# Differential attention: the two softmax maps are combined in one VectorE instruction, and the division by Z0 moves into the RMS norm

## The chip, the cores and the metric

The kernel runs on one core of a Trainium2 chip. The metric is the device time of one execution in microseconds (us); lower is better. The core's engines run side by side and wait for one another through semaphores: TensorE (PE, its weight loads as PEld), VectorE (DVE), ScalarE (ACT), GpSimd (POOL), and SyncE (SP), which here only starts DMAs.

## What is computed

Two layers of a hybrid network; each has a long convolution, a differential attention, and a pooling mixer. The change lies in the attention alone:

```python
s = jnp.einsum('bqhcd,bkhcd->bhcqk', qblk, kf) * scale
pr = jax.nn.softmax(s, axis=-1)
w = pr[:, :, 0] - lam * pr[:, :, 1]          # two maps per head
o = jnp.einsum('bhqk,bkhe->bqhe', w, vf)
...
o = rms_norm(o, p['subln_g']) * (1.0 - lam_init)   # over the head's 128 values
```

There are 4 heads per layer, 1024 latent queries over 1280 keys, and 128 prompt queries over 128 keys.

## The kernel before

Everything is in 32 bits. `build` runs the phases of a layer one after the other; `attention` is one of them, and runs twice. It goes head by head. A head has nine units of 128 queries: units 0 to 7 are latent queries (1280 keys), unit 8 is the prompt (128 keys). There are 4 heads in each of 2 layers, so 72 units, 8 of which are prompt units. The order on every engine is written out by hand, in the function `body` of each engine; the unit loop in it runs over `u` from 1, and works on three units at once: the scores of unit `u + 1`, the scaling of unit `u`, and the turning of unit `u - 1`.

- PE multiplies queries with keys into PSUM, once for each map (`scores`, c = 0 and 1).
- DVE takes the row's maximum (`maximum`, L1840), ACT the exponential with its sum over the row (`softmax`, L1683): map 0 goes to `prob0`, map 1 to `prob1`, the sums Z0 and Z1 to `total`.
- `scales` on DVE (L1843 to L1855) makes 1/Z0 and lam/Z1 from `total` (L1850, L1851), and scales `prob0` by 1/Z0 (L1854). `lam` already has its minus sign.
- `second_map` on ACT (L1690) scales `prob1` by lam/Z1.
- `combine` on POOL (L1778) adds the two; its semaphore `w` releases PE.
- PE turns the combined weights in three fills (`turn`, fills 0, 1, 2 of 4, 4 and 2 blocks); after each, ACT rounds what came out to the high part (`high`, L1699), and DVE makes the low part (`low`, L1860). The next fill waits for that, since all fills use one PSUM bank.
- Two units make a group; when a group is turned, PE multiplies it with the values (`with_v`, L1587). Group g is worked on during units 2g + 3 and 2g + 4.
- The RMS norm of a group: ACT squares (`take`), PE sums, DVE adds EPS (`means`), POOL takes the root (`inverse_root`), PE spreads it, DVE applies it (`scale`, L1876).

Once in a head POOL makes the low part of the values (`vl`, L1788), after ACT has rounded them (`vh`, L1733, at the end of unit 2's pass), and the low part of the next head's keys (`rest_of_keys`, L1761), after ACT has rounded those (`split_keys`, in unit 7's pass).

Of the kernel before, what the change touches and what calls it, by code (L numbers as in the profile page):

```python
# [8 lines left out]
ALU = mybir.AluOpType  # L9
ACT = mybir.ActivationFunctionType  # L10
# [1383 lines left out]
def attention(nc, A, O, l, ps, pr, ident, ones, qk, vrows, mix, hh, hl, h_keep):  # L1394
# [13 lines left out]
    with phase(nc, "attn") as ph:  # L1408
# [14 lines left out]
        wl = ph.sb("wl", [P, 2, KT, G * P], F32R)  # L1423
        nmax = ph.sb("nmax", [P, 2])
        total = ph.sb("total", [P, 2, 2])
        rinv = ph.sb("rinv", [P, 2])
        lam = ph.sb("lam", [P, 4])
        gain = ph.sb("gain", [P, 1])
        nk = ph.sb("nk", [P, P])
# [4 lines left out]
        power = ph.sb("power", [P, 1])  # L1434
        y = ph.sb("y", [P, G * P])
        names = ("lam", "lps", "lexp", "q", "v", "ctr", "kh", "kc", "kl", "kl1", "qh", "ql", "ql1", "cl", "vh", "vl", "nk", "nkst",
                 "hin", "s", "max", "exp", "rp", "t0", "t1", "w", "tr", "wh", "wl", "pv", "o", "sum", "mean", "rt", "bc", "y",
                 "st", "dve")
        S = {n: ph.sem(n) for n in names}
        fills = {u: [(a, min(4, n // P - a)) for a in range(0, n // P, 4)] for u, _, _, n in UNITS}  # L1440
# [13 lines left out]
        def area(width):  # L1454
            return ps[:, 7, 0:width]
# [19 lines left out]
        with nc.Block() as block:  # L1475
# [179 lines left out]
            @block.scalar  # L1655
            def _(act):
                act.sem_inc(S["exp"], 2)
                act.wait_ge(S["lps"], 1)
                nc.scalar.activation(lam[:, 2:4], ps[:, 6, 0:2], ACT.Exp).then_inc(S["lexp"], 1)

                def split_keys(h):
                    act.wait_ge(S["q"], NLOAD * (h + 1))

                    if not first(h):
                        act.wait_ge(S["s"], NX * h)
                    nc.scalar.copy(kh[:, :, 0:TS], kraw[:, :, 0:TS]).then_inc(S["kh"], 1)
                    nc.scalar.copy(kh[:, :, KEYS:NKEY], kraw[:, :, TS:NT]).then_inc(S["kh"], 1)
                    act.wait_ge(S["ctr"], h + 1)
                    nc.scalar.copy(kh[:, :, TS:KEYS], keys_turned).then_inc(S["kc"], 1)

                    if not first(h):
                        act.wait_ge(S["nkst"], 16 * h)
                    nc.scalar.copy(nk[:], new_turned).then_inc(S["nk"], 1)

                def softmax(h, u, c):
                    n = UNITS[u][3]
                    act.wait_ge(S["max"], NX * h + 2 * u + c + 1)


                    if c == 1 and u != 1 and not (u == 0 and first(h)):  # L1680
                        act.wait_ge(S["w"], NU * h + max(0, u - 1))
                    dst = prob1[:, u % 2] if c else prob0[:, u % 3]
                    nc.scalar.activation(dst[:, 0:n], flat[:, 1536 * c:1536 * c + n], ACT.Exp,  # L1683
                                         bias=nmax[:, c:c + 1], accum_out=total[:, u % 2, c:c + 1]
                                         ).then_inc(S["exp"], 1)

                def second_map(h, u):
                    n = UNITS[u][3]
                    act.wait_ge(S["rp"], NU * h + u + 1)
                    nc.scalar.activation(prob1[:, u % 2, 0:n], prob1[:, u % 2, 0:n], ACT.Copy, scale=rinv[:, 1:2]  # L1690
                                         ).then_inc(S["t1"], 1)

                def high(h, u, f):
                    act.wait_ge(S["tr"], f_all * h + F_OF[u] + f + 1)
                    at, cnt = fills[u][f]
                    if f == 0 and u % G == 0 and u != G:

                        act.wait_ge(S["pv"], NPV * h + max(0, u // G - 1) + 1)
                    nc.scalar.copy(weights(wh, u, at, cnt),  # L1699
                                   ps[:, 6, 0:cnt * P].rearrange("p (k c) -> p k c", c=P)  # L1700
                                   ).then_inc(S["wh"], 1)

                def take(h, g):

                    act.wait_ge(S["pv"], NPV * h + g + 2)
                    act.wait_ge(S["y"], NPV * h + g + 1)
                    width = group(g)[1]
                    nc.scalar.copy(og[:, 0:width], area(width))
                    nc.scalar.activation(sq[:, 0:width], area(width), ACT.Square).then_inc(S["o"], 1)

                def body(h, last):
                    for u in range(1, NU + 1):
                        if u >= 1:
                            high(h, u - 1, 0)
                        if u < NU:
                            second_map(h, u)
                        if u + 1 < NU:
                            softmax(h, u + 1, 0)
                        if u - 3 in LAST:
                            take(h, LAST[u - 3])  # L1720
                        if u >= 1 and len(fills[u - 1]) > 1:
                            high(h, u - 1, 1)
                        if u + 1 < NU:
                            softmax(h, u + 1, 1)
                        if u == NU - 2 and not last:
                            split_keys(h + 1)
                        if u >= 1 and len(fills[u - 1]) > 2:
                            high(h, u - 1, 2)
                        if u == 2:

                            act.wait_ge(S["v"], 48 * h + 48)
                            act.wait_ge(S["pv"], NPV * h + 1)
                            nc.scalar.copy(vh[:], vraw).then_inc(S["vh"], 1)  # L1733
                    if not last:
                        for c in range(2):
                            softmax(h + 1, 0, c)
                    take(h, NPV - 2)
                    if not last:
                        second_map(h + 1, 0)
                        for c in range(2):  # L1740
                            softmax(h + 1, 1, c)
                    take(h, NPV - 1)

                split_keys(0)

                act.wait_ge(S["v"], 48)
                act.dma_start(hh[:].bitcast(F32), h_keep[0]).then_inc(S["hin"], 16)
                act.dma_start(hl[:].bitcast(F32), h_keep[1]).then_inc(S["hin"], 16)
                for u in range(2):
                    for c in range(2):  # L1750
                        softmax(0, u, c)
                    if u == 0:
                        second_map(0, 0)
                heads(act, body)

            @block.gpsimd
            def _(pool):
# [12 lines left out]
                    pool.tensor_tensor(root[:, 0:n], mean[:, 0:n], power[:].to_broadcast([P, n]),  # L1770
                                       ALU.pow).then_inc(S["rt"], 1)

                def combine(h, u):

                    n = UNITS[u][3]
                    pool.wait_ge(S["t0"], NU * h + u + 1)
                    pool.wait_ge(S["t1"], NU * h + u + 1)
                    pool.tensor_tensor(prob0[:, u % 3, 0:n], prob0[:, u % 3, 0:n], prob1[:, u % 2, 0:n], ALU.add  # L1778
                                       ).then_inc(S["w"], 1)

                def body(h, last):
                    for u in range(1, NU + 1):
                        if u < NU:
                            combine(h, u)
                        if u == 2:

                            pool.wait_ge(S["vh"], h + 1)
# [3 lines left out]
                        if u == NU - 2 and not last:  # L1791
                            rest_of_keys(h + 1)
                    inverse_root(h, NPV - 2)
                    if not last:
                        combine(h + 1, 0)
                    inverse_root(h, NPV - 1)

                rest_of_keys(0)
                combine(0, 0)
                heads(pool, body)  # L1800

            @block.vector
            def _(dve):
# [39 lines left out]
                def scales(h, u):  # L1843

                    dve.wait_ge(S["exp"], NX * h + 2 * u + 4)

                    if u:
                        dve.wait_ge(S["t0"], NU * h + u)
                        dve.wait_ge(S["t1"], NU * h + u)
                    chain(dve.reciprocal(rinv[:], total[:, u % 2]))  # L1850
                    chain(dve.tensor_tensor(rinv[:, 1:2], rinv[:, 1:2], lam[:, 3:4], ALU.mult))  # L1851
                    dve.sem_inc(S["rp"], 1)
                    n = UNITS[u][3]
                    dve.tensor_scalar(prob0[:, u % 3, 0:n], prob0[:, u % 3, 0:n], rinv[:, 0:1], None, ALU.mult  # L1854
                                      ).then_inc(S["t0"], 1)  # L1855

                def low(h, u, f):
                    dve.wait_ge(S["wh"], f_all * h + F_OF[u] + f + 1)
# [6 lines left out]
                def means(h, g):  # L1865
                    dve.wait_ge(S["sum"], NPV * h + g + 1)
                    n = group(g)[1] // P
                    dve.tensor_scalar(mean[:, 0:n], area(n), 1.0 / DV, EPS, ALU.mult, ALU.add
                                      ).then_inc(S["mean"], 1)

                def scale(h, g):

# [46 lines left out]
                for c in range(2):  # L1919
                    maximum(0, 1, c)  # L1920
                with dve.Fori(0, HEADS - 1) as h:
                    with chain.loop(h, HEADS - 1, per=2 * NU):
                        body(h, False)
                body(HEADS - 1, True)

# [453 lines left out]
```

## Time and profile before

| | before |
|---|---|
| device time, median of 3 executions | 4571.57 us (4570.08 to 4590.66) |
| span of the profiled execution, first to last instruction | 4593.8 us |
| busy share of the span | PE 81%, PEld 73%, DVE 36%, ACT 27%, POOL 26% |
| mean granted TensorE clock | 0.886 of full speed |

The profiled execution is one of its own: its device time is not recorded apart from its span, which is 22.2 us longer than the median of the three timed executions.

How its rows are read. A row of the timeline has start (us from the span's start), duration (us), engine, line, operation, what it writes <- what it reads, their shapes, and in brackets the idle time of the engine just ahead of it with what ended that. A row of the grouped view or of the page has the count after an x, then busy us, mean ns of one, idle us ahead of them and its releasers. A row of the view of one line has the count, and the shortest, median and longest duration in ns, then first and last start in us. A row of the windows has the stretch, its length, the busy time and count of PE, PEld, DVE, ACT and POOL, the granted clock, DMA share and GB/s. Successive instructions on DVE and on ACT overlap a little in these records: the next one starts some hundredths of a us before the one ahead has ended.

### The profile page before, as it was taken

The numbers are of one execution on the slowest core, as the hardware profiler recorded it, in microseconds if no ns is written. First come the engines' busy times: TensorE is split into PE (matmuls) and PEld (weight loads), VectorE is DVE, ScalarE is ACT, GpSimd is POOL, SyncE is SP. The second block draws the span as 40 slices with busy tenths as digits, with TensorE's granted clock in tenths as the row PEclk, the third lists the DMA queues.
The fourth block names the chain that finished last, engine by engine and source line by source line (L and its number), as shares of the span: only waits on it lengthen the run. The fifth ranks groups of instructions, "written<-read, shape, count | busy, mean of one in ns | idle before, by whom it ended". The sixth has DMA issues, their size and how long they took to land. (4 is left out here: it accounts for less than half of the span.)

```text
span 4593.8 us, 53336 instructions
## 1 busy us (share of the span) xinstructions
PE 3727.9 (81%) x19468; PEld 3375.5 (73%) x19468; DVE 1665.4 (36%) x1950; ACT 1256.8 (27%) x1848; POOL 1175.2 (26%) x542
## 2 busy tenths in 40 slices
PE   3874999787577799999938849997875777999998
PEld 2664988565466699999926649885664567999998
DVE  4234323254666412121242343232546664121212
ACT  2232122122455412121122321221224563121211
POOL 2011121054343222212120121210543342212211
PEclk8877999888787899999968779998887888999999
DMA  2544211234511111110415442122445111111104
GB/s 85 185 132 182 87 64 71 93 128 160 173 36 45 46 54 65 34 68 30 141 54 185 135 180 87 63 78 88 134 157 167 37 44 53 51 62 37 64 32 149
DMA packets 156156, 428.99 MB, mean 93 GB/s; under 512 B 30202, under 2 KB 51966, under 8 KB 154688
## 3 DMA queue, kind: packets, MB, share of 16 engines
q1 hardware_dynamic: 139936, 379.55, 24.8%
q10 hardware_dynamic: 16128, 48.26, 2.9%
q8 instruction: 52, 0.85, 0.1%
q14 instruction: 40, 0.33, 0.0%
HBM read 312.38 MB, written 120.08 MB: 94 GB/s over the span
## 5 line engine op out<-in xcount | busy, mean ns | idle before, releaser
L2061 POOL TENSOR_TENSOR branch_wl<-branch_raw,branch_wh 128x1536 fp32r<-128x1536 f32 (+1 forms) x72 | 267.3, 3713 | 926.5 <-ACT branch_wh L2021 926.5
L127 PE MATMUL ps<-hh,branch_wh 128*128 128x384 f32 x1728 | 398.2, 338 | 41.2 <-POOL branch_wl L2061 24.2
L127 PE MATMUL ps<-hl,branch_wh 128*128 128x384 f32 x1728 | 396.2, 337 | 0.0
L127 PE MATMUL ps<-hh,branch_wl 128*128 128x384 f32 x1728 | 396.1, 337 | 0.0
L127 PEld LDWEIGHTS ps<-hh,branch_wh 128*128 128x128 f32 x1728 | 311.5, 190 | 44.5 <-issue 44.5
L2092 DVE TENSOR_TENSOR branch_gate<-ps,branch_gate 128x1152 f32<-128x1152 f32 x48 | 65.2, 1358 | 751.8 <-PE ps L127 751.8
L127 PEld LDWEIGHTS ps<-hl,branch_wh 128*128 128x128 f32 x1728 | 311.9, 190 | 0.0
L127 PEld LDWEIGHTS ps<-hh,branch_wl 128*128 128x128 f32 x1728 | 311.5, 190 | 0.0
L1292 POOL TENSOR_TENSOR conv_dl<-conv_draw,conv_dh 128x512 fp32r<-128x512 f32 x128 | 180.2, 1415 | 471.4 <-ACT conv_dh L1242 470.6
L1778 POOL TENSOR_TENSOR attn_prob<-attn_prob 128x1280 f32<-128x1280 f32 (+1 forms) x72 | 190.4, 2644 | 241.1 <-ACT attn_prob L1690 241.1
L127 PE MATMUL ps<-hh,mixin_wh 128*128 128x384 f32 x720 | 167.2, 340 | 102.2 <-POOL mixin_wl L943 97.0
L1840 DVE TENSOR_REDUCE attn_nmax<-ps 128x1 f32<-128x1280 f32 x144 | 194.7, 1353 | 43.9 <-PE ps L1547 43.7
L127 PEld LDWEIGHTS ps<-hh,mixin_wh 128*128 128x128 f32 x720 | 130.4, 191 | 106.6 <-issue 98.2
L1570 PE MATMUL ps<-ident,attn_prob 128*128 128x128 f32 x648 | 125.6, 313 | 101.1 <-DVE attn_wl L1860 100.6
L943 POOL TENSOR_TENSOR mixin_wl<-w_in_raw,mixin_wh 128x1024 fp32r<-128x1024 f32 x48 | 114.7, 2392 | 350.9 <-ACT mixin_wh L868 350.9
L2021 ACT CAST branch_wh<-branch_raw 128x1536 fp32r<-128x1536 f32 (+1 forms) x72 | 96.2, 1339 | 382.2 <-PE ps L127 382.1
L2027 ACT ACTIVATE branch_gate<-ps 128x1152 f32<-128x1152 f32 x48 | 54.5, 1135 | 524.8 <-PE ps L127 524.8
L1683 ACT ACTIVATE attn_prob<-ps,attn_nmax 128x1280 f32<-128x1280 f32 x144 | 176.1, 1223 | 68.3 <-DVE attn_nmax L1840 63.9
L868 ACT CAST mixin_wh<-w_in_raw 128x1024 fp32r<-128x1024 f32 x48 | 50.2, 1049 | 489.2 <-DMA w_in_raw<-in_w_in 371.2
L1570 PEld LDWEIGHTS ps<-ident,attn_prob 128*128 128x128 f32 x648 | 83.5, 159 | 127.4 <-DVE attn_wl L1860 93.6
L1547 PE MATMUL ps<-attn_kh,attn_qs 128*128 128x512 f32 (+2 forms) x400 | 133.6, 446 | 44.7 <-DVE attn_kl L1832 34.7
L127 PE MATMUL ps<-hl,mixin_wh 128*128 128x384 f32 x720 | 165.9, 338 | 0.0
(262 smaller groups left out, 8421.2 us busy)
## 6 DMA issues: line engine op xcount, KB each, us to landing
branch_raw<-in_w_mo SPq DMA_DIRECT2D x48, 768.0 KB, 4.2
H_dram<-fspec_hout ACTq DMA_DIRECT2D x100, 256.0 KB
fspec_araw<-in_w_ada SPq DMA_DIRECT2D x48, 512.0 KB, 4.6
conv_hs<-H_dram SPq DMA_DIRECT2D x32, 768.0 KB, 4.5
w_in_raw<-in_w_in SPq DMA_DIRECT2D x44, 512.0 KB, 3.8
fspec_draw<-in_dft_taps SPq DMA_DIRECT2D x68, 256.0 KB, 3.0
conv_draw<-in_dft_fwd SPq DMA_DIRECT2D x64, 256.0 KB, 2.6
conv_draw<-in_dft_inv SPq DMA_DIRECT2D x64, 256.0 KB, 2.6
```

What stands on the lines that cost most here:

```text
L127: last = pe.matmul(out, w[:, k, :], x[:, k, cols], start=(k == 0 and n == 0), stop=(k == kt - 1 and n == 2))
L943: pool.tensor_tensor(wl[:, b], raw[:, b], wh[:, b].bitcast(F32), ALU.subtract).then_inc(S["lo"], 1)
L1292: pool.tensor_tensor(dl[:, b], draw[:, b], dh[:, b].bitcast(F32), ALU.subtract).then_inc(S["lo"], 1)
L1547: last = pe.matmul(flat[:, 1536 * c + at:1536 * c + at + width], qs[:, c, q0:q0 + P], keys[:, c, k0 + at:k0 + at + width], start=(m == 0), ...
L1570: last = pe.transpose(ps[:, 6, q * P:(q + 1) * P], prob0[:, u % 3, (at + q) * P:(at + q + 1) * P], ident[:])
L1683: nc.scalar.activation(dst[:, 0:n], flat[:, 1536 * c:1536 * c + n], ACT.Exp, bias=nmax[:, c:c + 1], accum_out=total[:, u % 2, c:c + 1]).th ...
L1778: pool.tensor_tensor(prob0[:, u % 3, 0:n], prob0[:, u % 3, 0:n], prob1[:, u % 2, 0:n], ALU.add).then_inc(S["w"], 1)
L1840: dve.tensor_reduce(nmax[:, c:c + 1], flat[:, 1536 * c:1536 * c + n], AX_X, ALU.max, negate=True).then_inc(S["max"], 1)
L2021: nc.scalar.copy(wh[:, b, 0:size], raw[:, b, 0:size]).then_inc(S["hi"], 1)
L2027: nc.scalar.activation(three(gate[:, b]), banks(0)[:, :, 0:CH], ACT.Sigmoid).then_inc(S["sig"], 1)
L2061: pool.tensor_tensor(wl[:, b, 0:size], raw[:, b, 0:size], wh[:, b, 0:size].bitcast(F32), ALU.subtract).then_inc(S["lo"], 1)
L2092: dve.tensor_tensor(three(gate[:, b]), banks(1)[:, :, 0:CH], three(gate[:, b]), ALU.mult).then_inc(S["p"], 1)
```

## The change

`second_map` and `combine` are removed. In `scales` DVE makes one ratio, lam Z0 / Z1, and combines the maps itself: prob0 = prob1 x ratio + prob0. The weights are then too large by Z0, and so is the attention's output. The RMS norm takes that out again, since it divides by the root of the mean square: EPS is replaced in `means` by EPS x Z0^2, which `scales` writes to `zeps`.

```diff
                 def scales(h, u):
                     dve.wait_ge(S["exp"], NX * h + 2 * u + 4)
-                    if u:
-                        dve.wait_ge(S["t0"], NU * h + u)
-                        dve.wait_ge(S["t1"], NU * h + u)
-                    chain(dve.reciprocal(rinv[:], total[:, u % 2]))
-                    chain(dve.tensor_tensor(rinv[:, 1:2], rinv[:, 1:2], lam[:, 3:4], ALU.mult))
-                    dve.sem_inc(S["rp"], 1)
+                    z0, z1, to = total[:, u % 2, 0:1], total[:, u % 2, 1:2], ratio[:, u % 2:u % 2 + 1]
+                    at = 2 * (u // G) + u % G
+                    chain.mark(dve.scalar_tensor_tensor(out=zeps[:, at:at + 1], in0=z0, scalar=EPS, in1=z0, op0=ALU.mult,
+                                                        op1=ALU.mult))
+                    chain(dve.reciprocal(to, z1))
+                    chain(dve.scalar_tensor_tensor(out=to, in0=to, scalar=lam[:, 3:4], in1=z0, op0=ALU.mult,
+                                                   op1=ALU.mult))
                     n = UNITS[u][3]
-                    dve.tensor_scalar(prob0[:, u % 3, 0:n], prob0[:, u % 3, 0:n], rinv[:, 0:1], None, ALU.mult
-                                      ).then_inc(S["t0"], 1)
+                    dve.scalar_tensor_tensor(out=prob0[:, u % 3, 0:n], in0=prob1[:, u % 2, 0:n], scalar=to,
+                                             in1=prob0[:, u % 3, 0:n], op0=ALU.mult, op1=ALU.add).then_inc(S["w"], 1)
...
-                    dve.tensor_scalar(mean[:, 0:n], area(n), 1.0 / DV, EPS, ALU.mult, ALU.add
-                                      ).then_inc(S["mean"], 1)
+                    dve.scalar_tensor_tensor(out=mean[:, 0:n], in0=area(n), scalar=1.0 / DV,
+                                             in1=zeps[:, G * g:G * g + n], op0=ALU.mult, op1=ALU.add
+                                             ).then_inc(S["mean"], 1)
```

`mark` counts an instruction without waiting for it; a call of `chain` waits for all that were counted.

On DVE, one pass of the unit loop inside a head, from `scales` to the next unit's (`attn_nmax` is the maximum, `attn_wl` the low part), stood like this before:

```order
L1850 RECIPROCAL attn_rinv<-attn_total 128x2
L72 REGISTER_ALU
L1851 TENSOR_TENSOR attn_rinv<-attn_rinv,attn_lam 128x1
L72 REGISTER_ALU
L1854 TENSOR_SCALAR attn_prob<-attn_prob,attn_rinv 128x1280
L1840 TENSOR_REDUCE attn_nmax<-ps 128x1
L1858 REGISTER_ALU
L1860 TENSOR_TENSOR attn_wl<-ps,attn_wh 128x4x128
```

The same place now:

```order
L1825 SCALAR_TENSOR_TENSOR attn_zeps<-attn_total 128x1
L1827 RECIPROCAL attn_ratio<-attn_total 128x1
L72 REGISTER_ALU
L1828 SCALAR_TENSOR_TENSOR attn_ratio<-attn_ratio,attn_lam,attn_total 128x1
L72 REGISTER_ALU
L1831 SCALAR_TENSOR_TENSOR attn_prob<-attn_prob,attn_ratio 128x1280
L1817 TENSOR_REDUCE attn_nmax<-ps 128x1
L1835 REGISTER_ALU
L1837 TENSOR_TENSOR attn_wl<-ps,attn_wh 128x4x128
```

One small instruction is added at the head, and the large one takes two tensors instead of one; what follows keeps its order.

On ACT, one pass of the unit loop before (`attn_wh` is the rounded high part, L1683 the exponential):

```order
L1699 CAST attn_wh<-ps 128x4x128
L1690 ACTIVATE attn_prob<-attn_prob,attn_rinv 128x1280
L1683 ACTIVATE attn_prob,attn_total<-ps,attn_nmax 128x1280
```

The same place now:

```order
L1694 CAST attn_wh<-ps 128x4x128
L1684 ACTIVATE attn_prob,attn_total<-ps,attn_nmax 128x1280
```

The scaling of the second map is gone from between them, and nothing else moved on ACT.

## Rows read from the trace of the kernel before

**Rows 1.** Windows: the attention phase of each layer.
```profile
1218.00:1561.00 343.00, 249.12 (x1366) 211.82 (x1366) 218.71 (x333) 202.36 (x336) 135.87 (x63) 0.82 0.21 63
3509.00:3845.00 336.00, 245.40 (x1365) 209.01 (x1365) 219.12 (x332) 201.98 (x336) 135.89 (x63) 0.84 0.22 64
```

**Rows 2.** The page's costliest groups: the work that the change removes from POOL and ACT.
```profile
L1778 POOL TENSOR_TENSOR attn_prob<-attn_prob 128x1280 f32<-128x1280 f32 (+1 forms) x72 | 190.4, 2644 | 241.1 <-ACT attn_prob L1690 241.1
...
L1690 ACT ACTIVATE attn_prob<-attn_prob,attn_rinv 128x1280 f32<-128x1280 f32 (+1 forms) x72 | 90.6, 1259 | 12.8 <-DVEq L1852 12.8
```

**Rows 3.** Timeline of DVE: unit 6 of the first head, to the next reciprocal.
```profile
1262.79 0.15 DVE L1850 RECIPROCAL attn_rinv<-attn_total 128x2 f32<-128x2 f32 x1
1262.97 0.16 DVE L1851 TENSOR_TENSOR attn_rinv<-attn_rinv,attn_lam 128x1 f32<-128x1 f32 x1
1263.29 0.89 DVE L1854 TENSOR_SCALAR attn_prob<-attn_prob,attn_rinv 128x1280 f32<-128x1280 f32 x1 [0.16 <-DVE attn_rinv L1851]
1264.09 1.48 DVE L1840 TENSOR_REDUCE attn_nmax<-ps 128x1 f32<-128x1280 f32 x1
1265.49 0.68 DVE L1860 TENSOR_TENSOR attn_wl<-ps,attn_wh 128x512 fp32r<-128x512 f32 x1
1266.57 1.49 DVE L1840 TENSOR_REDUCE attn_nmax<-ps 128x1 f32<-128x1280 f32 x1 [0.39 <-PE ps L1547]
...
1269.81 0.42 DVE L1860 TENSOR_TENSOR attn_wl<-ps,attn_wh 128x256 fp32r<-128x256 f32 x1 [0.96 <-ACT attn_wh L1699]
1270.15 0.15 DVE L1850 RECIPROCAL attn_rinv<-attn_total 128x2 f32<-128x2 f32 x1
```

**Rows 4.** Timeline of ACT in the same unit.
```profile
1264.10 1.37 ACT L1690 ACTIVATE attn_prob<-attn_prob,attn_rinv 128x1280 f32<-128x1280 f32 x1
1265.61 1.33 ACT L1683 ACTIVATE attn_prob<-ps,attn_nmax 128x1280 f32<-128x1280 f32 x1
...
1268.09 1.33 ACT L1683 ACTIVATE attn_prob<-ps,attn_nmax 128x1280 f32<-128x1280 f32 x1
```

**Rows 5.** View of one line, for two lines of other phases: instructions of the new kind.
```profile
L987 DVE SCALAR_TENSOR_TENSOR mixin_conv<-mixin_u,mixin_cw,mixin_conv x24: 1420/1421/1423, 450.6 to 2887.1; 128x1154 f32<-128x1154 f32 x24
...
L1375 DVE SCALAR_TENSOR_TENSOR hyena_v<-hyena_v,conv_bias,conv_xp x16: 338/342/1382, 1010.3 to 3460.6; 128x128 f32<-128x128 f32 x16
```

**Rows 6.** Timeline of ACT, DVE, POOL: the values' low part, second head, unit 3.
```profile
1326.15 1.37 ACT L1733 CAST attn_vh<-attn_kraw 128x1408 fp32r<-128x1408 f32 x1
...
1326.62 0.16 DVE L1850 RECIPROCAL attn_rinv<-attn_total 128x2 f32<-128x2 f32 x1
...
1327.60 3.47 POOL L1788 TENSOR_TENSOR attn_vl<-attn_kraw,attn_vh 128x1408 fp32r<-128x1408 f32 x1 [1.72 <-ACT attn_vh L1733]
...
1335.33 0.42 DVE L1860 TENSOR_TENSOR attn_wl<-ps,attn_wh 128x256 fp32r<-128x256 f32 x1 [3.25 <-ACT attn_wh L1699]
```

**Rows 7.** Timeline of DVE and ACT: second map's maximum and exponential, two units.
```profile
1229.10 1.48 DVE L1840 TENSOR_REDUCE attn_nmax<-ps 128x1 f32<-128x1280 f32 x1
...
1230.69 1.33 ACT L1683 ACTIVATE attn_prob<-ps,attn_nmax 128x1280 f32<-128x1280 f32 x1 [0.18 <-DVE attn_nmax L1840]
...
3783.26 1.48 DVE L1840 TENSOR_REDUCE attn_nmax<-ps 128x1 f32<-128x1280 f32 x1
...
3785.54 1.35 ACT L1683 ACTIVATE attn_prob<-ps,attn_nmax 128x1280 f32<-128x1280 f32 x1
```

**Rows 8.** Windows: unit 5 of the first head and of the fourth.
```profile
1255.50:1262.80 7.30, 6.16 (x43) 5.27 (x41) 5.96 (x11) 5.32 (x8) 2.94 (x1) 1.00 0.46 90
1515.80:1524.00 8.20, 7.50 (x43) 6.62 (x42) 6.07 (x10) 5.32 (x8) 2.94 (x1) 0.82 0.05 16
```

**Rows 9.** View of one line: the small DVE product in every unit.
```profile
L1851 DVE TENSOR_TENSOR attn_rinv<-attn_rinv,attn_lam x72: 159/160/3166, 1220.0 to 3824.3; 128x1 f32<-128x1 f32 x72
```

**Rows 10.** Timeline of POOL and DVE: the first head's prompt unit.
```profile
1276.99 4.55 POOL L1761 TENSOR_TENSOR attn_kl<-attn_kraw,attn_kh 128x2048 fp32r<-128x2048 f32 x1 [0.27 <-ACT attn_kh L1667]
...
1278.41 3.15 DVE L1851 TENSOR_TENSOR attn_rinv<-attn_rinv,attn_lam 128x1 f32<-128x1 f32 x1
```

More of the change, by code:

```diff
@@ L1425, in attention @@
         total = ph.sb("total", [P, 2, 2])
-        rinv = ph.sb("rinv", [P, 2])
+        ratio = ph.sb("ratio", [P, 2])
+        zeps = ph.sb("zeps", [P, 2 * (QT // G + 1)])
         lam = ph.sb("lam", [P, 4])
@@ L1436, in attention @@
         names = ("lam", "lps", "lexp", "q", "v", "ctr", "kh", "kc", "kl", "kl1", "qh", "ql", "ql1", "cl", "vh", "vl", "nk", "nkst",
-                 "hin", "s", "max", "exp", "rp", "t0", "t1", "w", "tr", "wh", "wl", "pv", "o", "sum", "mean", "rt", "bc", "y",
+                 "hin", "s", "max", "exp", "w", "tr", "wh", "wl", "pv", "o", "sum", "mean", "rt", "bc", "y",
                  "st", "dve")
@@ L1685, in softmax @@
                                          ).then_inc(S["exp"], 1)
[L1687 to L1691, printed above, removed]
                 def high(h, u, f):
@@ L1714, in body @@
                             high(h, u - 1, 0)
-                        if u < NU:
-                            second_map(h, u)
                         if u + 1 < NU:
@@ L1738, in body @@
                     if not last:
-                        second_map(h + 1, 0)
                         for c in range(2):
@@ L1751, in _ @@
                         softmax(0, u, c)
-                    if u == 0:
-                        second_map(0, 0)
                 heads(act, body)
@@ L1771, in inverse_root @@
                                        ALU.pow).then_inc(S["rt"], 1)
[L1773 to L1779, printed above, removed]
                 def body(h, last):
                     for u in range(1, NU + 1):
-                        if u < NU:
-                            combine(h, u)
                         if u == 2:
@@ L1793, in body @@
                     inverse_root(h, NPV - 2)
-                    if not last:
-                        combine(h + 1, 0)
                     inverse_root(h, NPV - 1)
                 rest_of_keys(0)
-                combine(0, 0)
                 heads(pool, body)
@@ L1921, in _ @@
                 with dve.Fori(0, HEADS - 1) as h:
-                    with chain.loop(h, HEADS - 1, per=2 * NU):
+                    with chain.loop(h, HEADS - 1, per=3 * NU):
                         body(h, False)
```

## The prediction

> **What bounds the kernel now.** I read the windows first: the two attention phases take 343 and 336 us, and no engine is full in them, PE with 249 us busy, DVE with 219, ACT with 202, POOL with 136 [rows 1]. The change can act only there. With no full engine, waits decide, so I read the timeline of one unit inside a head, engine by engine. One pass lasts from one reciprocal to the next, 1262.79 to 1270.15, 7.36 us [rows 3]. DVE works through its list with hardly a gap: 1/Z and the product, the scaling of 0.89 us, a maximum of 1.48, a low part, the second maximum. Only two gaps are longer than 0.2 us: 0.39 before the second maximum, waiting for PE, and 0.96 before the last low part, waiting for ACT [rows 3]. The second gap is no slack. The last low part needs ACT's last rounding, which stands on ACT behind the second exponential, and that starts at 1268.09, 0.03 after the second maximum ended (1266.57 + 1.49) [rows 3, 4]. The first exponential also starts at once after its maximum: 1265.61 against 1264.09 + 1.48 [rows 3, 4]. So in such a unit the pace is one ring: DVE's scaling and maxima, ACT's exponential and rounding, DVE's last low part, the next unit's scaling. ACT's scaling of the second map ends before the first maximum does (1264.10 + 1.37 = 1265.47 against 1265.57), and POOL's sum is needed only by the next unit's turn: both lie beside the ring.
>
> **What the change removes.** POOL loses 190.4 us in 72 instructions, ACT 90.6 us in 72 [rows 2]. In a ring unit both were hidden, POOL's by a whole unit of lead and ACT's by DVE's first maximum. I book no gain there. Where ACT was behind DVE there is one, below.
>
> **What it adds on DVE.** Call d what `scales` gets longer by. Three terms.
> - The large instruction: a tensor times one scalar, 128x1280, took 0.89 us [rows 3]. Now it reads two tensors from SBUF with a scalar from memory. The same operation took 1421 ns at 1154 columns and at best 338 ns at 128 [rows 5]: (1421 - 338) / (1154 - 128) = 1.056 ns a column, and at 1280 columns 1421 + 126 x 1.056 = 1554 ns. Term: 1.55 - 0.89 = 0.66 us.
> - The added small instruction for EPS Z0^2: a small one takes 0.16 us [rows 9]; the reciprocal behind it doesn't wait for it, and successive DVE instructions overlap by 0.08 (1264.09 + 1.48 against 1265.49) [rows 3], so 0.08. Bounds: nothing, if wholly overlapped, and 0.18, the step from reciprocal to product, which has a wait [rows 3].
> - The ratio has two tensors and a scalar from memory: at 128 columns such a one took 338 ns, less 128 x 1.056 = 203 fixed [rows 5], against 0.16 for the product that it replaces [rows 9]: 0.04. Bounds 0 and 0.08.
> Sum: d = 0.66 + 0.08 + 0.04, some 0.80 us a unit; between 0.66 and 0.94. `means` reads one small column more: nothing, being as short as before. The chain's waits stay two, and the waits removed were for work long done.
>
> **What of d lies on the path.** 72 units [rows 9], five kinds, sorted by how the exponentials stand to their maxima in the timeline.
> - Ring units, 34 (units 4 and 6 of each head, unit 0, half of the units 5, most units 3). They pay d: 34 x 0.80 = 27.2 us. In units 4 and 6 DVE's gap of 0.39 looks able to swallow half of it, but the first exponential, ACT's work behind it and the second exponential hang on the first maximum, without a gap (1265.61 to 1268.09), so the second exponential moves by d all the same [rows 3, 4]. In unit 3 of later heads the last low part waited 3.25 us, for a fill that stands on PE behind the product with the values, and that needs POOL's low part of the values, 1327.60 to 1331.07 [rows 6]; this too moves with DVE (next part).
> - Units where ACT was late, 18 (units 1 and 2, two units 3): the second exponential started 0.11 us after its maximum's end in the first of them (1230.69 against 1229.10 + 1.48) and 0.80 in the last (3785.54 against 3783.26 + 1.48) [rows 7]. Without the second map's 1.37 us ACT is ready in time, so they pay d less this lateness, between 0 and 0.69. Most are nearer the last: 0.22 each, 4.0 us.
> - Units 5 with a low TensorE clock, 4: 8.20 us at a granted clock of 0.82 against 7.30 at 1.00 [rows 8]. PE holds DVE up there; between 0 and d, nearer 0: 0.2 each, 0.8 us.
> - Units 7, 8: the pass with the prompt's short maxima, in which ACT's rounding of the next keys makes DVE wait. Between 0 and d: 0.55 each, 4.4 us.
> - Prompt units, 8: the large instruction is short there, and six of them stand still until POOL's keys are done. 0.4 each for the three small steps behind that, 2.4 us.
> Sum: 27.2 + 4.0 + 0.8 + 4.4 + 2.4 = 38.8 us. With d at its bounds and the others in proportion: 29 to 48 us.
>
> **A shared port.** In six units the small product took not 0.16 but about 3.15 us: it started at 1278.41 and ended at 1281.56, when POOL's key instruction ended (1276.99 + 4.55 = 1281.54) [rows 9, 10]. The large instruction reads two tensors from SBUF like that product, so whichever of it and POOL's `vl` comes first holds the other. In rows 6 it would start at 1326.62 + 0.08 + 0.18 + 0.32 = 1327.20 and end at 1328.75; `vl` came at 1327.60. So POOL waits, not DVE, and `vl` ends about as much later as the scaling does, since before it ran beside the shorter scaling (0.89 us from about 1327.12) at the same place. That is why units 3 pay d. These rows show only the case in which POOL came first. If POOL held DVE in either order, each unit 3 would pay as in rival 3, and the sum would be 14 us more; I take 38.8, since `vl` today ran through beside a scaling that had begun before it. The Trainium skill (SBUF — State Buffer, Who interferes with whom) has an exclusive lock here, taken for its whole length by whichever of a GpSimd instruction that reads SBUF and a VectorE instruction with two SBUF inputs starts first. By that rule the sum is 38.8 while DVE comes first and 14 more when POOL does; the 3.15 us agree with its second half, and no row here shows the first.
>
> **The sum against the measured times.** The profiled execution's span is 4593.8 us, so its own sum is 4632.6; it is 22 us above the median. The added time is a difference inside the attention phases and goes onto the median as it is: 4571.6 + 38.8 = 4610.4, 0.85% more. For this kernel about 0.5%, 23 us, can be told from no change.
>
> **Rivals.**
> 1. *ACT sets the pace, and the change is not slower.* If the two-tensor instruction took about what the scaling takes, only ACT's relief would be left: up to the lateness of 0.11 to 0.80 in 18 units, at 0.45 some 8 us, less 0.12 x 34 = 4 us for the small steps: 4568. It decides below about 1.0 us for the large instruction. Against it stands 1421 ns at 1154 columns [rows 5]. Chance 0.07, of which 0.03 for more than 0.5% faster.
> 2. *Hidden in part.* Ring units may have slack on PE and ACT that one unit's rows don't show. If the 16 units 4 and 6 swallowed the gap of 0.39 and the mixed kinds all paid nothing, 27.2 - 6.2 = 21 us remain: 4593, no change by the bound. 0.08.
> 3. *POOL wins the port.* The margin is 1327.60 - 1327.20 = 0.40 us. If `vl` came first, the large instruction would end only at about 1331.07 + 1.5 = 1332.6; two maxima (2.9), a low part (0.6), exponential (1.3) and rounding (0.4) put the last low part at 1337.8 instead of 1335.33. That is 2.5 us, 1.7 more than d, in 8 units: 14 us, 4624. 0.10.
> 4. *TensorE's clock falls in more units.* PE's share of a ring unit sinks as the unit grows. At 0.82 a unit took 0.9 us more [rows 8]; DVE's d covers part of it. At 0.5 for 20 units: 10 us, 4620. The opposite is as possible in the units that are low now. 0.10.
> 5. *The two-tensor form runs at half speed.* At twice 1280 x 1.056 ns, plus the fixed 0.2, it would take 2.9 us, d would be 2.1, and 38.8 x 2.1 / 0.8 = 102 us give 4673. Against it: 1421 ns at 1154 columns is no half speed [rows 5]. 0.03. The Trainium skill (Vector Engine (DVE) Microarchitecture Reference, Points that are easy to get wrong) says that this form halves its throughput with two SBUF sources that aren't bf16; the rows disagree.
>
> **The numbers.** My forecast, slower by 29 to 48 us, has 0.62. The predicted time is 4610. The range reaches from 4590, the upper part of rival 2, to 4632, above rivals 3 and 4; outside are rival 1, part of 2, and 5. Faster 0.03; no change 0.04 + 0.08 = 0.12; slower 0.62 + 0.10 + 0.10 + 0.03 = 0.85.
>
> **What would show it.** The large instruction at 1.5 to 1.6 us, 64 times; ring units of about 8.1 us instead of 7.36; POOL's `vl` longer than 3.47 us by some 0.7; ACT's second exponential close behind its maximum in all units; DVE busy about 50 us more, POOL 190 less. I am wrong if ring units keep 7.4 us, if the large instruction takes under 1.0 us or over 2, or if DVE stands 3 us in units 3.

## The result, and the profile after

The change makes the kernel slower: 4610.62 us (4600.67 to 4622.10, six executions) against 4574.80 us (4570.08 to 4590.66, six executions) of the kernel before, measured in the same comparison; the ratio is 1.007, 95% interval 1.0053 to 1.0086, so 24 to 39 us. The profiled execution took 4612.7 us, of which 1.7 lie around its span.

Section 1 of the page of the changed kernel, busy us by engine:

```profile
PE 3739.1 (81%) x19468; PEld 3380.6 (73%) x19468; DVE 1714.0 (37%) x2022; ACT 1179.8 (26%) x1776; POOL 990.9 (21%) x470
```

ACT lost 77 us and POOL 184 (1256.8 and 1175.2 before); DVE gained 48.6 (1665.4) and 72 instructions. Some 260 us of work went, 49 came, and the time rose: only where the 49 came counts.

The view of single lines of the changed kernel (count; shortest, median, longest ns):

```profile
L1831 DVE SCALAR_TENSOR_TENSOR attn_prob<-attn_prob,attn_ratio x72: 351/1552/1555, 1223.3 to 3842.2; 128x1280 f32<-128x1280 f32 x64, 128x128 f32<-128x128 f32 x8
...
L1825 DVE SCALAR_TENSOR_TENSOR attn_zeps<-attn_total x72: 149/151/3348, 1222.8 to 3841.7; 128x1 f32<-128x1 f32 x72
...
L1768 POOL TENSOR_TENSOR attn_vl<-attn_kraw,attn_vh x8: 3956/4112/4154, 1245.6 to 3802.5; 128x1408 fp32r<-128x1408 f32 x8
```

The large instruction takes 1552 ns (0.89 us before [rows 3]) and never more than 1555. POOL's `vl` takes 4112 ns; its median before was 3464. The longest `zeps` stood behind POOL's key instruction, as the small product did before [rows 9, 10].

DVE's timeline of the changed kernel, unit 6 of the first head, the place of [rows 3]:

```profile
1268.84 0.15 DVE L1825 SCALAR_TENSOR_TENSOR attn_zeps<-attn_total 128x1 f32<-128x1 f32 x1
1268.91 0.16 DVE L1827 RECIPROCAL attn_ratio<-attn_total 128x1 f32<-128x1 f32 x1
1269.10 0.22 DVE L1828 SCALAR_TENSOR_TENSOR attn_ratio<-attn_ratio,attn_lam,attn_total 128x1 f32<-128x1 f32 x1
1269.36 1.55 DVE L1831 SCALAR_TENSOR_TENSOR attn_prob<-attn_prob,attn_ratio 128x1280 f32<-128x1280 f32 x1
1270.83 1.48 DVE L1817 TENSOR_REDUCE attn_nmax<-ps 128x1 f32<-128x1280 f32 x1
1272.23 0.68 DVE L1837 TENSOR_TENSOR attn_wl<-ps,attn_wh 128x512 fp32r<-128x512 f32 x1
1272.82 1.48 DVE L1817 TENSOR_REDUCE attn_nmax<-ps 128x1 f32<-128x1280 f32 x1
...
1276.45 0.42 DVE L1837 TENSOR_TENSOR attn_wl<-ps,attn_wh 128x256 fp32r<-128x256 f32 x1 [0.87 <-ACT attn_wh L1694]
1276.79 0.15 DVE L1825 SCALAR_TENSOR_TENSOR attn_zeps<-attn_total 128x1 f32<-128x1 f32 x1
1276.86 0.16 DVE L1827 RECIPROCAL attn_ratio<-attn_total 128x1 f32<-128x1 f32 x1
```

From the head of `scales` to the first maximum it is 1270.83 - 1268.84 = 1.99 us, 1.30 before (1264.09 - 1262.79). So d, by which `scales` got longer, is 0.69 here, not 0.80. The period is 1276.86 - 1268.91 = 7.95 us, 0.59 more. The gap of 0.39 before the second maximum, waiting for PE, is gone.

ACT's timeline of the same unit, its two exponentials:

```profile
1272.34 1.33 ACT L1684 ACTIVATE attn_prob<-ps,attn_nmax 128x1280 f32<-128x1280 f32 x1 [2.08 <-DVE attn_nmax L1817]
...
1274.66 1.36 ACT L1684 ACTIVATE attn_prob<-ps,attn_nmax 128x1280 f32<-128x1280 f32 x1
```

The first starts 0.03 after its maximum's end (1270.83 + 1.48 = 1272.31). The second starts 0.36 after the end of its own (1274.30): ACT's work between the two, 2.32 us, ends last now. Before, the two starts lay 2.48 apart.

The second head's unit 3, the place of [rows 6], DVE first and then POOL (this unit took 9.05 us before, at a granted clock of 0.81, and 8.30 now; of the other seven before, six took 7.6 and one 7.8):

```profile
1334.53 1.55 DVE L1831 SCALAR_TENSOR_TENSOR attn_prob<-attn_prob,attn_ratio 128x1280 f32<-128x1280 f32 x1
...
1341.98 0.42 DVE L1837 TENSOR_TENSOR attn_wl<-ps,attn_wh 128x256 fp32r<-128x256 f32 x1 [1.50 <-ACT attn_wh L1694]
...
1334.98 4.15 POOL L1768 TENSOR_TENSOR attn_vl<-attn_kraw,attn_vh 128x1408 fp32r<-128x1408 f32 x1 [17.79 <-ACT attn_vh L1726]
```

DVE's instruction began 0.45 us ahead of `vl` and was not held; `vl` was.

All 72 units, by the mean time from one reciprocal to the next, both layers together, worked out from the timelines (units 7 and 8 are taken together; the last prompt unit of a layer has no end and is left out; "foreseen" is the prediction's sum split by unit):

| unit | count | before us | after us | after - before, in all | foreseen |
|---|---|---|---|---|---|
| 0, first heads | 2 | 6.25 | 6.36 | +0.2 | 1.6 |
| 0, later heads | 6 | 9.91 | 9.97 | +0.4 | 4.8 |
| 1, 2 | 16 | 7.78 | 7.64 | -2.2 | 3.5 |
| 3 | 8 | 7.81 | 8.91 | +8.8 | 5.2 |
| 4, 6 | 16 | 7.40 | 8.05 | +10.5 | 12.8 |
| 5 | 8 | 7.82 | 8.04 | +1.8 | 4.0 |
| 7 and 8 | 14 | | | +4.5 | 6.8 |
| sum | 70 | 633.0 | 657.1 | +24.1 | 38.7 |

Outside attention the two profiled executions differ by 7 us in the other direction, where nothing was changed; so a profile's sum is good to some us only, and the 24.1 agree with the lower end of the timed 24 to 39.

### The profile page after: what moved, and what is told of

Its sections match the earlier page's. It is cut to its first block and busy times, and to the rows that moved or that the text cites. A ratio compares the mean times of both kernels' runs of the same rounds, so it can differ in the third digit from the quotient of the medians.

```text
span 4611.0 us, 52978 instructions
## 1 busy us (share of the span) xinstructions
PE 3739.1 (81%) x19468; PEld 3380.6 (73%) x19468; DVE 1714.0 (37%) x2022; ACT 1179.8 (26%) x1776; POOL 990.9 (21%) x470
## 5 line engine op out<-in xcount | busy, mean ns | idle before, releaser
L127 PE MATMUL ps<-hh,mixin_wl 128*128 128x384 f32 x720 | 165.5, 337 | 0.0
```

The lines of the kernel that those rows point to most:

```text
L127: last = pe.matmul(out, w[:, k, :], x[:, k, cols], start=(k == 0 and n == 0), stop=(k == kt - 1 and n == 2))
```

## The experiments

All ratios are to the kernel before, on the same chip. "Attention" is the sum of the table above in that run's profile.

**The second tensor alone.** In the changed kernel, the large instruction reads map 0 only:

```diff
-  dve.scalar_tensor_tensor(out=prob0[...], in0=prob1[...], scalar=to, in1=prob0[...], op0=mult, op1=add)
+  dve.tensor_scalar(prob0[...], prob0[...], to, None, ALU.mult)
```

> After, with the large instruction reading one tensor (prob0 times the ratio; map 1 is left out of the weights). Theory (the two-tensor form is what makes the unit longer): it falls from 1.55 to 0.89 us, ring units from 8.0 to 7.3 us, and the time to that of before less some us of ACT's relief: 4563 to 4578, 35 to 45 us under after. Rival (the small steps, the shared port or PE's clock make the loss): it stays above 4595.

Measured: 4584.44 us, ratio 0.9989 (0.9977 to 1.0001); attention 627.9. The line of the large instruction in its profile:

```profile
L1831 DVE TENSOR_SCALAR attn_prob<-attn_prob,attn_ratio x72: 285/886/890, 1212.1 to 3810.1; 128x1280 f32<-128x1280 f32 x64, 128x128 f32<-128x128 f32 x8
```

All else of the change is in this kernel, and the loss is gone: by the ratios it is 0.8%, some 37 us, under the changed kernel. So the second tensor, with 1552 instead of 886 ns, is the loss. It also ends the longer hold on `vl`, which takes 3478 ns again; the run with the values earlier, below, tells the two apart. Units 4 and 6 take 7.54 and 7.43.

**The relief alone.** In the kernel before, ACT's second map on 128 columns; and apart from it, POOL's sum on 128 columns:

```diff
-  nc.scalar.activation(prob1[:, u % 2, 0:n], prob1[:, u % 2, 0:n], ACT.Copy, scale=rinv[:, 1:2])
+  nc.scalar.activation(prob1[:, u % 2, 0:P], prob1[:, u % 2, 0:P], ACT.Copy, scale=rinv[:, 1:2])
```

> Before, with ACT's scaling of the second map cut to 128 of 1280 columns (the rest of map 1 stays unscaled), all waits kept. Theory (it was beside the ring except where ACT was late): units 4 and 6 stay at 7.4 us, units 1 and 2 fall by 0.3 to 0.7 us, together 5 to 10 us faster than before, 4565 to 4570. Rival (ACT set the pace): units 4 to 6 shorten by up to 1 us, 20 us or more faster, under 4555.

> Before, with POOL's sum cut to 128 of 1280 columns (the rest of map 0 goes on without map 1), all waits kept. Theory (a unit of lead hides it): within 3 us of before, ring units at 7.4. Rival (POOL's 2.9 us are on the path of the next turn): 10 us or more faster.

Measured: 4582.18 us, 0.9984 (0.9972 to 0.9996), and 4582.19 us, 0.9990 (0.9978 to 1.0002). The sum on POOL was hidden: of units 1 to 6 no kind moved by more than 0.12 on average. ACT's 0.97 us a unit are worth some 7 us in all (2 to 13). In the units that were called ACT-late they show as expected: units 2 fell from 7.76 to 6.93, units 1 of later heads from 8.05 to 7.62; units 4 and 6 stayed within 0.1. But units 5 fell too, from 7.82 to 7.27 on average, and units 7 and 8 took 11 us more in all in this profile, so that attention as a whole fell by no more than 5.5 us. The relief in units 2, 0.83, is more than d; so in the changed kernel they come out at 7.62, below before.

**Without `zeps`.** The changed kernel without that instruction, with EPS as a constant:

```diff
-  chain.mark(dve.scalar_tensor_tensor(out=zeps[:, at:at + 1], in0=z0, scalar=EPS, in1=z0, op0=mult, op1=mult))
-  dve.scalar_tensor_tensor(out=mean[:, 0:n], in0=area(n), scalar=1.0 / DV, in1=zeps[...], op0=mult, op1=add)
+  dve.tensor_scalar(mean[:, 0:n], area(n), 1.0 / DV, EPS, ALU.mult, ALU.add)
```

> After, without the instruction for EPS Z0^2 (means adds a constant EPS as before, which weighs otherwise against the unscaled output). Theory: 0.07 to 0.08 us less in every unit, 3 to 6 us under after, 4603 to 4608, which the timing can hardly tell; the trace shows ring units of 7.9 instead of 8.0. Rival (the small steps make half of the loss): 15 us or more under after.

Measured: 4609.47 us, 1.0041 (1.0024 to 1.0057); attention 656.3. From the head of `scales` to the first maximum it is 1.91 us instead of 1.98, and the shortest units 4 and 6 take 7.86 or 7.87 (12 of 16) instead of 7.94 or 7.95 (8 of 16): 0.07 to 0.08 for the small instruction, where 0.08 was booked. The profile's attention is only 0.8 us shorter, since units 7 and 8 took 9 us more there while units 3 took 5.6 less: all eight units 3 take 8.2. By the ratios it is some 13 us less, from two separate comparisons whose intervals touch; the size in time stays open.

**The values earlier.** The changed kernel with `vh` and `vl` one pass earlier, so that nobody waits for `vl`:

```diff
-                        if u == 2:
+                        if u == 1:
```

> After, with ACT's rounding of the values and POOL's low part of them one unit earlier (at the end of unit 1's pass). Theory (POOL's instruction, held by the two-tensor one, is on unit 3's path): units 3 fall from 8.3 to 9.5 us to about 8.0, the rest stays, 3 to 10 us under after. Rival (units 3 are long for PE's sake alone): they stay above 8.2 and the time is that of after.

Measured: 4614.33 us, 1.0062 (1.0045 to 1.0079); attention 658.9. The shortest units 3 fell from 8.30 to 7.62, since nobody waits for `vl` any more (it still takes 4142 ns). But three of the eight still took 9.0 to 9.1 at a granted clock of 0.81, units 7 and 8 took 7.9 us more in all, and the time did not move: the wait for `vl` is not what the loss is made of. The same edit in the kernel before:

> Before, with the values rounded one unit earlier and nothing else. Theory: units 3 fall from 7.6 to about 7.3 us, 0 to 4 us faster than before, not to be told by the time. Rival (the values are on the path in every head): 10 us or more.

Measured: 4583.53 us, 1.0003 (0.9992 to 1.0013); `vl` 3487 ns. No change in time, as expected.

**The large instruction twice.** In the changed kernel, one more such instruction ahead of it, writing `prob1`:

```diff
+  chain(dve.scalar_tensor_tensor(out=prob1[...], in0=prob1[...], scalar=to, in1=prob0[...], op0=mult, op1=add))
```

> After, with a second two-tensor instruction of 1280 columns in every unit ahead of the one there (it writes map 1, so the weights are changed). Theory (a unit pays what DVE's scaling gets longer by, once no gap is left): the added 1.5 to 1.7 us show in full in units 1 to 7 and 0 of each head, 64 x 1.6 = 100 us more than after, ratio to before 1.027 to 1.032. Rival (much of an added DVE time is swallowed by PE and ACT, as with the first 0.7): 50 to 70 us more, ratio 1.018 to 1.022.

Measured: 4740.34 us, 1.0360 (1.0345 to 1.0375); attention 794.2, 137 more than the changed kernel, where 100 was expected. Units 4 and 6 grew by 1.69 and 1.72, so the added 1.58 goes into them in full. Units 3 grew by 5.03, to 13.94. DVE's and POOL's timeline in one of them:

```profile
1343.97 1.55 DVE L1831 SCALAR_TENSOR_TENSOR attn_prob<-attn_prob,attn_ratio 128x1280 f32<-128x1280 f32 x1
1345.56 4.34 DVE L1833 SCALAR_TENSOR_TENSOR attn_prob<-attn_prob,attn_ratio 128x1280 f32<-128x1280 f32 x1
...
1344.43 4.13 POOL L1768 TENSOR_TENSOR attn_vl<-attn_kraw,attn_vh 128x1408 fp32r<-128x1408 f32 x1 [20.97 <-ACT attn_vh L1726]
```

`vl` began during the first large instruction and was held until its end; then it held the second, 4.34 us instead of 1.55, in all eight units 3. That is rival 3, in a kernel in which it does happen. It costs some 5.03 - 1.7 = 3.3 us a unit over what the added instruction costs elsewhere, twice its price in the prediction; this makes 27 of the 37 us that this run took beyond its expectation.

**The norm's trick, with the sum left on ACT and POOL.** From the changed kernel: ACT scales map 1 by the ratio, POOL adds, and DVE keeps `zeps`, reciprocal and ratio, without the instruction on 1280 columns:

```diff
-  dve.scalar_tensor_tensor(out=prob0[...], in0=prob1[...], scalar=to, in1=prob0[...], op0=mult, op1=add)   # DVE
+  nc.scalar.activation(prob1[...], prob1[...], ACT.Copy, scale=ratio[:, u % 2:u % 2 + 1])                   # ACT
+  pool.tensor_tensor(prob0[...], prob0[...], prob1[...], ALU.add)                                           # POOL
```

> After's division in the norm, but the maps are combined as before by ACT and POOL: ACT scales map 1 by lam Z0/Z1, ahead of its first rounding, POOL adds, DVE makes only the small ratio. Theory (DVE's step in the ring decides): scales falls from 1.30 to about 0.55 us, units 5 and 0 fall by 0.4 to 0.7 us under before, units 4 and 6 by 0 to 0.2 since PE's scores hold the second maximum there; 8 to 20 us faster than before. Rival (the gain is eaten since ACT is the bound as soon as DVE is shorter): within 5 us of before.

Measured: 4575.19 us, 0.9977 (0.9964 to 0.9990); attention 621.2. The same with ACT's order of before (rounding first, then the second map):

> The same with ACT's order as it was before (first rounding, then map 1, then the exponential). Theory: map 1's 1.37 us now end after the first maximum and hold the first exponential, so most of DVE's gain is lost: 0 to 8 us faster than before, slower than the kernel with the new order by 5 us or more. Rival (ACT's order is of no matter): the two are equal.

Measured: 4575.95 us, 0.9973 (0.9962 to 0.9983): no effect of the order is seen in the time, and that theory fell. Both with the earlier values:

> The kernel with ACT and POOL and the new order, and the values rounded one unit earlier. Theory: units 3 fall to about 7.4 us, some 3 to 8 us below the kernel without it, 12 to 25 us faster than before. Rival: the rounding on ACT at the end of unit 1 makes units 2 longer by as much.

> The norm's division with ACT and POOL combining in ACT's old order, and the values rounded one unit earlier. Theory: units 3 fall from 7.6 to about 7.0 us, the sum of both gains, 13 to 20 us faster than before, ratio 0.9956 to 0.9972. Rival: units 1 and 2 get longer by as much, ratio as without it, 0.997 to 0.998.

Measured: 4573.85 us, 0.9965 (0.9951 to 0.9978), and 4577.71 us, 0.9981 (0.9968 to 0.9994). Units 3 fell to 6.81 and 7.18 on average, but neither time can be told from that without the edit, and the second missed its expectation of 0.9956 to 0.9972. DVE's timeline of the first of these two, a unit 6:

```profile
1258.87 0.22 DVE L1850 SCALAR_TENSOR_TENSOR attn_ratio<-attn_ratio,attn_lam,attn_total 128x1 f32<-128x1 f32 x1
1259.31 1.49 DVE L1839 TENSOR_REDUCE attn_nmax<-ps 128x1 f32<-128x1280 f32 x1 [0.22 <-DVE attn_ratio L1850]
...
1262.39 1.49 DVE L1839 TENSOR_REDUCE attn_nmax<-ps 128x1 f32<-128x1280 f32 x1 [0.65 <-PE ps L1548]
```

The whole scaling of 0.89 us is gone from DVE, and the unit still takes some 7.4 us: the gap before the second maximum grew from 0.39 to 0.65, and ends when PE has the scores. DVE no longer sets the pace there. These four kernels are faster than the kernel before by 0.2 to 0.35%, and so than the changed one by about 0.9 to 1%. The first is less than the 0.5% that the prediction took as the least that can be told, but all four intervals lie below 1.

They also show what `vl` takes with no large instruction of DVE beside it; the view of its line in the first of the four:

```profile
L1787 POOL TENSOR_TENSOR attn_vl<-attn_kraw,attn_vh x8: 3184/3188/3207, 1234.3 to 3767.4; 128x1408 fp32r<-128x1408 f32 x8
```

That is 3188 ns, against 3464 before and 4112 in the changed kernel.

## Why the prediction was right, and where its steps were off

The path was right: DVE's longer instruction, in units whose pace is the ring, with nearly no gain from what left ACT and POOL. That the total came out so near is in part luck. In the table every kind of unit but units 3 cost less than foreseen, and units 3 more, and the profile's sum of 24.1 lies below the forecast's 29 to 48; the timed difference lies inside. The forecast of 4610 was set on 4571.6, the median of three executions; the 4610.62 that was measured stands against 4574.80.

- **The large instruction.** Foreseen 1554 ns from its rows at 128 and 1154 columns [rows 5]; measured 1552. The one-tensor run shows that it is the whole loss. Rival 1, which needed under 1.0 us, and rival 5, which needed 2.9, fall with it. But half speed is what the new form has against the old one: from 128 to 1280 columns it takes (1552 - 351) / 1152 = 1.04 ns a column, and the one-tensor form, in the one-tensor run, (886 - 285) / 1152 = 0.52. Counted from the one-tensor form, the rule of the Trainium skill (Vector Engine (DVE) Microarchitecture Reference, Points that are easy to get wrong) on halved throughput agrees with these runs. Rival 5 halved the speed of [rows 5] once more; those rows are of the two-tensor form itself, so they could not speak against the rule.
- **d.** Foreseen 0.80, measured 0.69. `zeps` costs 0.07, the step to the reciprocal behind it (1268.84 to 1268.91), where 0.08 was booked. The term that was mis-sized is the ratio's, +0.04: the large instruction starts 0.45 after the reciprocal (1268.91 to 1269.36), where the scaling started 0.50 after it [rows 3], so this term is -0.05.
- **Units 4 and 6, "nothing is swallowed".** Nearly: 0.59 of 0.69 in the unit shown. The two exponentials came 0.16 closer, since the second no longer waits for PE's late scores, but for ACT's own work. The step held the distance between the exponentials fixed, which it was not. With it one of the prediction's signs failed: the second exponential was to be close behind its maximum in all units, and in all 16 units 4 and 6 it starts 0.35 or 0.36 behind.
- **Units 0, booked as ring units at d each.** They paid almost nothing in the profiles. There the RMS norm's last step (L1876, L1854 now) waited for PE's spreading of the root. The rows of before, DVE and PE:

```profile
1305.58 0.48 DVE L1876 SCALAR_TENSOR_TENSOR attn_y<-attn_og,attn_gain,ps 128x256 f32<-128x256 f32 x1 [0.79 <-PE ps L1604]
...
1304.23 1.22 PE L1604 MATMUL ps<-ident,attn_root 128*128 128x128 f32 x4 [1.27 <-POOL attn_root L1770]
```

and of the changed kernel, the same place:

```profile
1313.85 0.48 DVE L1854 SCALAR_TENSOR_TENSOR attn_y<-attn_og,attn_gain,ps 128x256 f32<-128x256 f32 x1 [0.27 <-PE ps L1605]
...
1313.00 0.71 PE L1605 MATMUL ps<-ident,attn_root 128*128 128x128 f32 x4 [1.93 <-POOL attn_root L1760]
```

  The same four matmuls took 1.22 us before, at a granted clock of 0.50, and 0.71 after, at 1.00. Over the whole unit, four of the six units 0 of later heads had 0.65 or 0.66 before, and all six have 0.78 to 0.80 after. These 0.51 us pay most of d in those four. The other two had 0.78 and 0.83 before as well; the row in the first of them:

```profile
3595.69 0.71 PE L1604 MATMUL ps<-ident,attn_root 128*128 128x128 f32 x4 [1.26 <-POOL attn_root L1770]
```

  These two did get longer, from 9.70 to 10.09 and from 9.37 to 9.90. So the step was right where the clock stayed, and the clock hid it elsewhere. Rival 4 named this ("the opposite is as possible in the units that are low now"), but the sum had no term for it. What raised the clock was not tried by itself.
- **Units 1 and 2.** The step was right (ACT's second exponential now starts 0.03 to 0.12 after its maximum there), its size was not: the lateness was taken as 0.58 of 0.80, and the short second map gives 0.83 in units 2. So they gained 2.2 us instead of paying 3.5. The lateness was read from the second exponential alone; the first one started up to 1.15 us after its maximum in these units.
- **Units 5.** The four at a clock of 0.82 were booked as held up by PE. With ACT's second map cut short all eight take 7.27 at 1.00, so ACT's map was on that path too, and its removal pays part of d there: 1.8 us instead of 4.0.
- **The shared port and units 3.** DVE came first in all eight, by 0.45 us in the unit shown (0.40 foreseen), and `vl` grew by 0.65 (0.7 foreseen). The reason given was not so: `vl` did not run through beside the scaling of before. It takes 3188 ns with no large instruction beside it and 3464 beside the scaling, so the one-tensor form held it already, by 0.28. The conclusion holds: `vl` ends later by as much as the instruction beside it does. Four units 3 take 8.30, against 7.6 in most of before: that is d, as the step said. The other four take 9.5, and there rival 4 came true. PE's timeline in one of these, and windows in it and in the unit shown above (stretch, length, busy PE, PEld, DVE, ACT, POOL, granted clock, DMA):

```profile
1426.52 0.66 PE L1571 MATMUL ps<-ident,attn_prob 128*128 128x128 f32 x4 [2.17 <-DVE attn_wl L1837]
1427.61 0.58 PE L1588 MATMUL ps<-attn_wh,attn_vh 128*128 128x256 f32 x1 [0.44 <-POOL attn_vl L1768]
1427.98 0.41 PE L1588 MATMUL ps<-attn_wl,attn_vh 128*128 128x256 f32 x1
```

```profile
1424.00:1426.00 2.00, 0.35 (x2) 0.02 (x1) 2.00 (x3) 0.10 (x1) 2.00 (x1) 1.00 0.00 0
1426.00:1428.00 2.00, 1.05 (x6) 0.82 (x7) 2.00 (x3) 1.82 (x4) 1.48 (x1) 0.77 0.00 0
1428.00:1430.00 2.00, 2.00 (x11) 2.00 (x11) 0.52 (x1) 1.39 (x2) 0.00 (x0) 0.50 0.53 150
...
1340.00:1342.00 2.00, 2.00 (x18) 1.91 (x17) 0.50 (x2) 1.79 (x3) 0.00 (x0) 1.00 0.71 177
```

  PE stood idle for 2.17 us behind DVE's low part, which d had made later (1.43 in the same unit before), and for 0.44 more; then the granted clock fell from 1.00 to 0.50, its lower level of 1.2 GHz, just where the 15 products with the values ran. They took 1427.61 to 1430.94, 3.33 us, against 1339.27 to 1341.31, 2.04 us, in the unit shown above, where PE had been busy at the lower level before and came back to 1.00. That is 1.3 us in each of four units. All four idled for 2.17 to 2.20; the other four, which idled for 0.92 or less there, kept the clock. But the length of the idle time alone does not decide. A unit 3 of the run with the values earlier, PE's timeline and then a window:

```profile
3541.56 0.66 PE L1571 MATMUL ps<-ident,attn_prob 128*128 128x128 f32 x4 [2.16 <-DVE attn_wl L1837]
```

```profile
3541.00:3543.00 2.00, 1.44 (x12) 1.45 (x13) 2.00 (x3) 1.84 (x3) 0.00 (x0) 1.00 1.04 233
```

  It idled for 2.16, the clock stayed at 1.00 and its products took 2.03. And of the six units 3 of before that idled for 1.43 to 1.52, one fell (the one of [rows 6], 9.05 us) and five did not. So that d's longer wait brings the falls fits these rows but is not shown, and what else decides is open. Rival 4 gave 10 us to such falls; they cost some 5 here, where before had one of 1.4, and units 0 had the opposite. Rival 3 did not occur. The rule of the Trainium skill (SBUF — State Buffer, Who interferes with whom), an exclusive lock for whichever starts first, agrees with both halves now: `vl` held here, DVE held in the run with the large instruction twice.
- **The sum.** Part of rival 2 is true (units 0 and the ACT-late ones), part of rival 4 too (units 3), and the profile's 24 us lie nearer rival 2's 21 than the 38.8; the timed 0.7%, 32 us, lies between. Which is nearer is not settled: in the two runs of before's order whose time did not differ from it (short sum, earlier values) attention took 629.5 and 627.0, so the 633.0 of before's profiled execution may be 3 to 6 us too much.

## What to carry to other kernels

Work that is taken off engines with slack is worth only what of it ended a wait: here some 260 us went, and the cut on ACT alone was worth 2 to 13 us, that on POOL nothing that could be told from zero. Work put on the engine in the ring is paid nearly in full where the ring sets the pace, 0.59 of 0.69 us in such a unit; over all units 24 us (profile) to 32 (timed) were paid of 64 x 0.69 = 44. Before merging a scaling and a sum into one VectorE instruction, price it by the number of large tensors that it reads: here 1552 ns for two and 886 for one. The algebra (the division moved into the norm) and the merge were two changes: the first without the second took the large instruction off DVE and gave the fastest kernels here, 0.2 to 0.35% under before.

## What was not expected of the hardware

- The granted clock fell inside a single unit: in four units 3 it went from 1.00 to 0.50 after PE had idled for 2.17 to 2.20 us, and the next products took 3.33 us instead of 2.04. So the same d cost 0.7 us in one unit 3 and 1.9 in another. Another unit 3, after 2.16 us of idling, kept 1.00.
- A VectorE instruction that reads one large tensor also held POOL's `vl`: 3464 ns beside it, 3188 without it, 4112 beside the one that reads two.
- A small instruction's price does not add up from durations: the ratio takes 0.22 us where the product took 0.16 [rows 9], yet the large instruction starts 0.26 behind its start, where the scaling started 0.32 behind the product's.
